# A ninth row slot for the expert gathers, with two normalised rows kept instead of three

## What was changed

The slots become nine, and gather n uses slot n modulo 9 (before, k modulo 8 with k the number within the step). HP, the indices and the gates hold two rows instead of three. When a pair of chunks is normalised, the first goes to HP and the second to HN, a view of the scratch SD, from which TensorE transposes it for the queries; a new stage, renorm, writes the second chunk's HP from X once more, in the first chunk's step, after the second half of the pair's queries. The reload of the gain waits for that. The output of the squares, which nobody reads, becomes a view of half a row of A, and the keyed indices overwrite the found indices in place.

```diff
-SLOTS = 8
+SLOTS = 9
-HPB = 3
+HPB = 2
...
-    residual(1) + ask_second(2, 2) + embed(0, 2) + keys_values(4),
+    residual(1) + ask_second(2, 2) + stages_of(["renorm"], 3, 1) + embed(0, 2) + keys_values(4),
     residual(2) + attention(4) + ask_first(4, 2),
-    residual(3) + ask_second(4, 2) + embed(2, 2) + keys_values(6),
+    residual(3) + ask_second(4, 2) + stages_of(["renorm"], 5, 1) + embed(2, 2) + keys_values(6),
     residual(4) + attention(6) + ask_first(6, 2),
-    residual(5) + ask_second(6, 2) + embed(4, 2),
+    residual(5) + ask_second(6, 2) + stages_of(["renorm"], 7, 1) + embed(4, 2),
...
+    "renorm": lambda g, n: [2, 0],
...
-        sq_out = sb("sq_out", [P, D], BF16)
-        keyed = sb("keyed", [P, PH, 2, TOPK], U32)
+        sq_out = A[:, 1, D // 2:D].bitcast(BF16)
+        HN = SD[:, 0:D]
...
-                    sp.wait_ge(hp_ready, g0 + 2)
+                    sp.wait_ge(hp_ready, before("hp_ready", "renorm", g0 + 1) + 1)
                     sp.dma_start(gain[:], gains[2 + g0 // NC:3 + g0 // NC, :].broadcast_to([P, D])
...
-                    n, s = g * KSEL + k, k % SLOTS
+                    n, s = g * KSEL + k, (g * KSEL + k) % SLOTS
...
-                    pe.wait_ge(hp_ready, g0 + i + 1)
+                    pe.wait_ge(hp_ready, before("hp_ready", "fnorm", g0) + i + 1)
                     pe.wait_ge(t_copied, before("t_copied", "fnorm", g0) + i)
-                    transposes(HP[:, (g0 + i) % HPB, :], DB).then_inc(t_filled, 1)
+                    transposes(HP[:, g0 % HPB, :] if i == 0 else HN, DB).then_inc(t_filled, 1)
...
-                    nc.vector.scalar_tensor_tensor(HP[:, g % HPB, :], X[:, g % NC, :], r, gain[:, :], ALU.mult, ALU.mult
-                                                   ).then_inc(hp_ready, 1)
+                    nc.vector.scalar_tensor_tensor(HP[:, g % HPB, :] if i == 0 else HN, X[:, g % NC, :], r, gain[:, :],
+                                                   ALU.mult, ALU.mult).then_inc(hp_ready, 1)
+
+            def renorm_stage(g, n):
+                m = norm_number("fnorm", g - 1, 1)
+                nc.vector.scalar_tensor_tensor(HP[:, g % HPB, :], X[:, g % NC, :], rstd[:, m:m + 1], gain[:, :],
+                                               ALU.mult, ALU.mult).then_inc(hp_ready, 1)
+                yield
+                dve.wait_ge(hp_ready, before("hp_ready", "renorm", g) + 1)
...
                 step(nc.vector.tensor_tensor(
-                    keyed[:, hs, :, :].rearrange("p h e j -> p (h e) j"),
+                    top_u[:, i, hs, :, :].rearrange("p h e j -> p (h e) j"),
                     top_u[:, i, hs, :, :].rearrange("p h e j -> p (h e) j"),
                     place[:, :].unsqueeze(1).broadcast_to([P, 2 * nh, TOPK]), ALU.bitwise_or))
...
-                s = k % SLOTS
+                s = n % SLOTS
```

More of the change, by code:

```diff
@@ L225, in incs @@
         "add": dict(m_copied=1, b_copied=second, x_ready=n, normed=n if g0 >= NC else 0),
+        "renorm": dict(hp_ready=1),
         "tail": dict(normed=1, t_filled=2, t_copied=2),
@@ L1341, in rank_stage @@
                         v.rearrange("p (h k j) -> p h k j", h=nh, k=TOPK),
-                        keyed[:, hs, p, :].unsqueeze(2).broadcast_to([P, nh, TOPK, TOPK]),
+                        top_u[:, i, hs, p, :].unsqueeze(2).broadcast_to([P, nh, TOPK, TOPK]),
                         wanted[:, p, 0:nk].rearrange("p (h k) -> p h k", h=nh).unsqueeze(3)
@@ L1617, in _ @@
                           latent=latent_stage, dq=dq_stage, uqp=uqp_stage, heads=heads_stage, wo=wo_stage,
-                          residual=residual_stage, enorm=enorm_stage, add=add_stage, tail=tail_stage)
+                          residual=residual_stage, enorm=enorm_stage, add=add_stage, tail=tail_stage,
+                          renorm=renorm_stage)
             late = []
@@ L1625, in add_late @@
                     g, k = divmod(n, KSEL)
-                    s, Xc = k % SLOTS, X[:, g % NC, :]
+                    s, Xc = n % SLOTS, X[:, g % NC, :]
                     dve.wait_ge(weighted, n + 1)
```

## What the kernel has to compute

```python
def peer_mixer(h, w_q, sub_keys, u, v):        # h = rmsnorm(x, ffn_norm)
    q = (h @ w_q).reshape(B, S, PEER_HEADS, 2, PEER_DHALF)
    s = jnp.einsum('bshpc,hpnc->bshpn', q, sub_keys)
    top_s, top_i = lax.top_k(s, PEER_TOPK)
    ...                                        # best 16 of the 256 sums of each of 8 heads
    gate = jax.nn.softmax(best_s, axis=-1)
    a = jnp.einsum('tkd,td->tk', u[ii], hh)
    w = gg * jax.nn.gelu(a)
    return jnp.einsum('tk,tkd->td', w, v[ii])

for i in range(DEPTH):
    h = rmsnorm(x, mix_norm[i])
    x = x + (pool_mixer(h, ...) if i < N_A else mla_mixer(h, ...))
    x = x + peer_mixer(rmsnorm(x, ffn_norm[i]), peer_wq[i], peer_keys[i], peer_u[i], peer_v[i])
    g = jax.nn.sigmoid(rmsnorm(x, ple_norm[i]) @ ple_wg[i])
    x = x + g * (p[i] @ ple_wp[i])
return rmsnorm(x, final_norm)
```

## Where the time went without the edit

| | |
|---|---|
| Median of three runs | 2887.83 us |
| The profiled execution | 2894.77 us, span 2893.0 us |
| Busy: TensorE (PE), VectorE (DVE), ScalarE (ACT), GpSimd (POOL) | 2281.1, 2142.1, 1072.7, 1278.6 us |
| Moved by DMA | 1175.37 MB, 406 GB/s over the span |
| of it by the queue of the gathers | 1073.81 MB |
| 1024 gathers, issue to landing | median 14.3 us |
| Chain that ended last | PE 35%, DMA 34%, DVE 19%, ACT 5%, issue 4% |
| GpSimd's wait for the first indices | 36.9 us |

### Profiler output for the unedited kernel

The page is one execution under the profiler, slowest core; times in us unless marked ns, Lnnn a source line. Parts: engine busy times, 40 slices in busy tenths (PEclk is TensorE's granted clock), DMA queues, the critical chain, the costliest instruction groups (busy, mean ns, idle before and its releaser), DMA issues.

```text
span 2893.0 us, 23323 instructions
## 1 busy us (share of the span) xinstructions
PE 2281.1 (79%) x6572; PEld 1176.2 (41%) x6572; DVE 2142.1 (74%) x4486; ACT 1072.7 (37%) x3181; POOL 1278.6 (44%) x1029
## 2 busy tenths in 40 slices
PE   6787777977879987888687999799967788766555
PEld 4444233522534543455253455346624333222112
DVE  6877768885797667757979766676696788677776
ACT  2433324333244433632324443364332244333222
POOL 2353543454443444444433344444344344555652
PEclk8999988998999998999899999899989899987777
DMA  8999999999999999999999999999999999999995
GB/s 357 416 386 419 413 420 397 409 420 420 420 383 411 420 420 420 419 420 420 395 420 394 418 410 419 420 400 398 420 392 420 419 387 415 419 420 420 420 420 234
DMA packets 164787, 1175.37 MB, mean 406 GB/s; under 512 B 18481, under 2 KB 19889, under 8 KB 23601
## 3 DMA queue, kind: packets, MB, share of 16 engines
q0 software_dynamic: 147456, 1073.81, 90.4%
q1 hardware_dynamic: 16624, 98.24, 8.3%
q10 hardware_dynamic: 576, 1.84, 0.2%
HBM read 1171.71 MB, written 2.10 MB: 406 GB/s over the span
## 4 chain that ended last, share of the span: by engine, by line
PE 35%; DMA 34%; DVE 19%; ACT 5%; issue 4%; POOL 2%; DVEq 0%; SPq 0%; ACTq 0%; POOLq 0%
DMA slot<-in_uv,idx 34%; PE acc L931 19%; DVE slot L1638 7%; DVE X L1629 2%; PE B L685 2%; PE M L603 2%; PE B L603 2%; PE M L873 2%; POOL slot L580 2%; PE M L685 1%; ACT diag L1156 1%; PE B L873 1%; ACT w L1150 1%; DVE SD L1266 1%; DVE top_u L1271 1%
## 5 line engine op out<-in xcount | busy, mean ns | idle before, releaser
L931 PE MATMUL acc<-slot,diag 128*128 128x512 f32 x2904 | 1558.1, 677 | 576.8 <-ACT diag L1156 575.3
L580 POOL DMA_INDIRECT slot<-in_uv,idx x1024 | 1278.3, 1248 | 1571.9 <-PE acc L931 1106.0
L1638 DVE CUSTOM_DVE_ANT_0 slot<-slot,HP 128x1024 f32<-128x1024 f32 x1024 | 1244.1, 1221 | 602.6 <-DMA slot<-in_uv,idx 593.1
L931 PEld LDWEIGHTS acc<-slot,diag 128*128 128x128 f32 x2904 | 575.0, 210 | 1416.9 <-ACT diag L1156 846.0
L1148 ACT ACTIVATE act_a<-a 128x1 f32<-128x1 f32 x1024 | 206.7, 202 | 1629.7 <-DVE a L1638 1628.6
L1629 DVE SCALAR_TENSOR_TENSOR X<-slot,w,X 128x1024 f32<-128x1024 f32 x297 | 380.6, 1282 | 24.0 <-ACT w L1150 23.9
L1150 ACT ACTIVATE w<-act_a,gate 128x1 f32<-128x1 f32 x1024 | 301.7, 295 | 33.2
L1156 ACT ACTIVATE diag<-cst,w 128x128 f32<-128x128 f32 x726 | 291.5, 402 | 23.8
L685 PE MATMUL B<-TT,w 128*128 128x256 f32 (+1 forms) x448 | 88.0, 351 | 0.0
L685 PE MATMUL M<-TT,w 128*128 128x256 f32 (+1 forms) x448 | 87.3, 349 | 0.0
L685 PEld LDWEIGHTS B<-TT,w 128*128 128x128 f32 x448 | 77.3, 193 | 20.6 <-issue 13.0
(11 more groups left out here) (201 smaller groups left out, 1559.9 us busy)
## 6 DMA issues: line engine op xcount, KB each, us to landing
w<-in_wq SPq DMA_DIRECT2D x28, 1024.0 KB, 9.1
slot<-in_uv,idx POOLq DMA_INDIRECT x1024, 14.3
w<-in_ple_wg SPq DMA_DIRECT2D x8, 1024.0 KB, 9.0
w<-in_w_o SPq DMA_DIRECT2D x8, 1024.0 KB, 9.2
w<-in_w_dq SPq DMA_DIRECT2D x6, 1024.0 KB, 9.5
w<-in_w_uq_nope SPq DMA_DIRECT2D x8, 768.0 KB, 8.5
w<-in_ple_wp SPq DMA_DIRECT2D x5, 1024.0 KB, 10.5
slot<-in_wq SPq DMA_DIRECT2D x4, 1024.0 KB, 15.6
```

Source lines behind the costliest of these rows:

```text
L580: nc.gpsimd.indirect_dma_start(out=slot[s][:], out_offset=None, in_=uv[g // NC], in_offset=bass.IndirectOffsetOnAxis(ap=idx[:, g % HPB, k: ...
L931: last = nc.tensor.matmul(acc[:, half * 512:half * 512 + 512], diag[adds_on_pe(n) % DIAGS][:], slot[s][:, D + half * 512:D + half * 512 + ...
L1638: nc.vector.tensor_tensor_reduce(out=slot[s][:, 0:D], in0=slot[s][:, 0:D], in1=HP[:, g % HPB, :], scale=1.0, scalar=0.0, op0=ALU.mult, op1 ...
```

## Timing with the edit

About level: a run takes 0.2% less time than it did.

The changed kernel takes 2884.44 us (median of 16 runs, 2883.60 to 2886.11) where the kernel before, over 16 runs, takes 2888.86 us: ratio 0.998, 95% interval 0.9972 to 0.9987. It is faster by 4.4 us, a fifth of the 22 us that were forecast.

A forecast was written before the change was run, and what follows sets the result against it. The prediction took the gather of expert rows at 420 GB/s to bound the kernel. From 2,888 us it took 24 for the ninth slot and added 2 for renormalisation and waiting loads: 2,866 us, range 2,850 to 2,884.

The forecast's parts named there:

- what stood against it: Three more normalisations of 1.28 us on VectorE and the wait holding back weight loads: some 2 us lost in all.
- What bounds the kernel: The gather of expert rows: 1,175 MB at 420 GB/s, about 2,800 us; only windows where the rate falls can be won back.
- Start and tail: The parts of the kernel without gathers, about 45 us, claimed not to change.
- The ninth slot: In low-rate windows the transfer queue runs one slot, 2.5 us, longer while engines freeing slots lag: 24 us won.
- each cluster of low windows: Some fourteen clusters each return the smaller of loss and 2.5 us: about 30 us, taken as 24 because some lie close.
- The sum of losses: Shortfall against 420 GB/s over all 15 us windows between first and last gather: about 50 us.
- The new stage: Three more normalisations of 1.28 us in stages where VectorE is nearly full, plus the weight loads' wait: some 2 us.
- Late weight loads: Weight loads after the second gain wait for the renormalisations: a cost within the some 2 us.
- The strongest case against: In the dips TensorE or VectorE needs longer than the rows; the slot shifts idle time: 2,893 us; slower given 0.10.
- Its other half: Renormalisations and late weights add to the chain three times, part of the 2,893 us case; slower given 0.10.

## Review

### Why the time fell by 4 us and not by 22

The main cause: the ninth slot won 10 to 12 us and not 24, and the new normalisation stage took 11.5 us back, not by its work but by its place in the schedule. With only that stage's share in the schedule set from 2 to 0, all its work kept, the changed kernel takes 2872.94 us instead of 2884.44.

The terms add up, by medians (places: the gathers of a step at which the parts of the other stages stand):

| step | us | moves by |
|---|---|---|
| the kernel before | 2888.9 | |
| weight loads behind the gain as late as in the change | 2883.9 | -4.9 |
| the rest of the change's work, eight slots, old places | 2883.4 | -0.5 |
| the ninth slot | 2872.9 | -10.4 |
| the new stage's two shares: the whole change | 2884.4 | +11.5 |

By their 95% intervals these times are known to some 2 to 5 us against the kernel before, so that the -0.5 isn't told from nothing. The last two steps are clear: the runs with nine slots and old places (2870.12 to 2874.23 us) lie below all runs with eight (2880.13 to 2893.38) and all of the whole change (2883.60 to 2886.11).

Two terms of the forecast failed. Of the 17.6 us between the 22 us forecast and the 4.4 measured, 13.6 lie in the slot's gain (10.4 instead of 24), and 4 in what stood against it (6 instead of 2, as 11.5 lost by the places less 5.5 won by the rest).

- **What bounds the kernel: right.** The forecast said that the gathers run at 420 GB/s and that only the dips, the stretches in which the rate falls below that, can be won back. Every variant moves the same 1175.37 MB, and in the traces the time won or lost shows as dips closed or opened. (Start and tail, forecast at about 45 us without gathers, are 37.7 us before the first gather and 29 after the last has landed; they hardly change, so the sum doesn't hang on it.)
- **The ninth slot, forecast at 24 us: right in kind, over twice too large, and the larger of the two misses.** It measured 10.4 us with the old places (2883.38 to 2872.94) and 11.6 us with the new ones (2896.06 to 2884.44). The rule that each cluster of low windows gives back the smaller of its loss and 2.5 us was too kind: with the old places the stretch of 810 to 870 us rose from 396 to 418 GB/s by the ninth slot, but that of 480 to 555 us stayed (394 and 393) and that of 1530 to 1590 us hardly moved (368 and 373). The sum of losses had also been read from an execution of 2894.77 us, 6 us above that kernel's median.
- **The new stage, forecast at some 2 us for three normalisations and the loads that wait for them: the step that failed in its mechanism.** The work was the wrong thing to price. With eight slots, the old places and all that work and waiting, the kernel was 5.5 us faster than before. The stage's two shares cost 11.5 us with nine slots, 12.7 us with eight, and 16 us when an empty stage with the same shares was put into the kernel before. In all kernels with these shares, and in none without, VectorE waits 3.9 us and 1.4 to 2.5 us for TensorE in the latent stage, the first of those that prepare keys and values. There the schedule moves two parts of TensorE a gather later, while VectorE's parts behind them stay where they were; of the 43 parts that move none was moved alone, so that it is these is argued and not shown. When VectorE goes on it runs seven dot products and an addition without a gap. GpSimd, writing a gather's descriptors, gets through only when that run ends: 9.07 and 9.08 us instead of 4.20 and 5.34. No gather is started for that time, and the rate falls to 258 and 297 GB/s in windows of 15 us.
- **How much of it the lockout is.** With waits that break up just these two bursts, the changed kernel takes 2878.34 us, about 6 us less, its longest write 2.0 us. By the traces the other half lies at the same two places: against 420 GB/s the stretches of 900 to 975 and 1650 to 1710 us lose 16.5 us in the changed kernel (375 and 361 GB/s), 6.9 with the bursts broken up (403 and 393) and 2.6 with the share of 0 (407 and 418). What of the 4 us between the last two the added waits cost VectorE is not settled.
- **Late weight loads, forecast as a cost: the sign was wrong.** Delayed alone in the kernel before, they won 4.9 us (2883.93). Early, they took room at a time when the transfers were full anyway, and later, while TensorE ran the gates, the gathers alone couldn't keep the transfers busy (347 to 401 GB/s at 2330 to 2380 us). Issued 65 us later, the weights fill that stretch, and the rate stays at 419 to 421. In both traced kernels with the early loads that dip is there, in all with the late ones it is gone; with eight slots and the old places part of it came back as a dip behind (378 GB/s at 2400 to 2430 us).
- **The strongest case against** had been that TensorE or VectorE needs longer than the rows in the dips, so that the slot only shifts the idle time. For the whole kernel it didn't hold: the slot won over 10 us with either set of places. For the stretches of 480 to 555 and 1530 to 1590 us, which the slot left as they were, it may; no run tests what bounds them. Its other half, that renormalisation adds to the chain, came true in another way.
- The first theory after the result, that the deeper queue lengthens the bursts, fell as well: with eight slots both writes of 9.08 us were there.
- With the share of 0 the kernel would have landed in the forecast range of 2,850 to 2,884 us, and that would have been luck: about 5.5 of its 15.9 us come from what the forecast had booked as a cost.

### What to carry to other kernels

When a schedule places parts by shares, a new part is a change to every part behind it: price the places, and test them alone, with an empty part, before the work is blamed (here the empty part cost 16 us). Where gathers are started by GpSimd, look in the trace for single descriptor writes that are far above their median (here 9.07 us against 0.94), and at what VectorE does from their start to their end. When transfers bound the kernel, a load that isn't urgent can do better where the gathers can't fill the queue than as early as its buffer allows; here that won 4.9 us.

### What the runs showed of the hardware

In the changed kernel two of GpSimd's descriptor writes, begun in the last 0.13 us of the first dot product of a long run on VectorE, lasted until that run had ended and 0.8 us more: a run to 953.05 us ended a write at 953.85, one to 1682.78 us ended a write at 1683.60. With waits between the dot products no write was above 2.0 us. The Trainium skill, in "SBUF — State Buffer", section "SBUF: two separate sides", says that GpSimd and VectorE share a pair of ports under an exclusive lock, and that descriptors written by GpSimd starve while VectorE holds it. The trace agrees that a gather's start waits for VectorE: a write beside an idle VectorE takes 0.94 us, one begun inside a dot product up to 2.0. The page has the lock last for one instruction, though; here six more dot products and an addition in a row held the write off, while in the same kernel the other 1022 writes, many of them begun inside a long run of VectorE too, took at most 2.0 us. The measurement decides: one gap between two instructions is not always enough. Why it was not enough behind just this stage stays open; the copy ahead of both bursts was replaced by an addition, and the writes stayed at 9.08 us.
